# A decoder step on eight cores: sample caches loaded by converting transfers in one go, their output copies on another queue a period later

### What does this kernel compute?

```python
def _layer(h, ...):
    xn = _rmsnorm(h, ln_mix)
    zq, zf, zi, zg, sq, sk, sv = _split(xn @ w_in)
    o_hg, S_new = _hgrn2(zq, zf, zi, zg, lb, hg_norm, S0)     # recurrent state, 4 heads of 128 x 128
    if ck is None:                                            # prompt
        o_swa = _swa_prompt(q, k, v, sinks)
    else:                                                     # sample: 128 cached keys and values per sequence
        o_swa, k_buf, v_buf = _swa_sample(q, k, v, ck, cv, sinks)
    h = h + jnp.concatenate([o_hg, o_swa], axis=-1) @ w_out
    u = _rmsnorm(h, ln_mlp) @ w_up
    return h + jnp.square(jax.nn.relu(u)) @ w_down, S_new, k_buf, v_buf

def _swa_sample(q, k_new, v_new, ck, cv, sinks):
    kk = jnp.concatenate([ck, k_new], axis=1)                 # 128 + 8 positions
    vv = jnp.concatenate([cv, v_new], axis=1)
    ...
    return o, kk[:, -WB:], vv[:, -WB:]                        # the last 128 positions go out again
```

### What does the change do?

The four key and four value loads all go out when group 3's projections are set up. They are transfers from f32 memory straight into bf16 tiles; the casts on GpSimd are gone. The tile of converted keys now holds all 16 sequences and lies on the first two `T.S0` buffers. States 2 and 3 are requested ahead of the transposes, states 0 and 1 after them. The copies of the caches to the outputs move from the GpSimd queue in `back` (start of period 2) to the SP queue at the start of period 4. The scratch memory for GpSimd's transfer descriptors goes from 1024 to 2048 bytes per partition; the pool `M` gives up 1 KB.

```diff
-    nc = bass.Bass("TRN2", target_bir_lowering=False, dynamic_dma_scratch_size=1024)
+    nc = bass.Bass("TRN2", target_bir_lowering=False, dynamic_dma_scratch_size=2048)
...
-    MBYTES = 38 * 1024 + 256
+    MBYTES = 37 * 1024 + 256
...
-        T.ckb = sc.take([4, 128], BF16)
+        T.ckb = Buf(M[:, 0:2048].rearrange("p (s c) -> p s c", s=16))
+        T.ckb.al = tuple(T.S0[0:2])
+        for b_ in T.S0[0:2]:
+            b_.al = b_.al + (T.ckb,)
+        sc.spans.append((0, 4096, T.ckb))
...
-    def cache_load(T, c4):
-        k32, v32 = T.S0[2 * (c4 % 2)], T.S0[2 * (c4 % 2) + 1]
-        for b32, src in ((k32, ck_d), (v32, cv_d)):
-            P.dma(b32.ap.rearrange("p (s c) -> p s c", s=4), src[c4 * 4:(c4 + 1) * 4].rearrange("s k c -> k s c"),
-                  writes=[b32], sem="sc%d" % T.S0.index(b32), q="pool")
+    def cache_load(T):
+        for dst, src, sem in ((T.ckb, ck_d, "sck"), (T.cvb, cv_d, "scv")):
+            for c4 in range(4):
+                P.dma(dst.ap[:, c4 * 4:(c4 + 1) * 4, :], src[c4 * 4:(c4 + 1) * 4].rearrange("s k c -> k s c"),
+                      writes=[dst] if c4 == 0 else [], sem=sem, q="pool")
+            dst.w = (sem + "_pool", P.dcnt[sem + "_pool"])
...
     def sample_caches(T):
         for c4 in range(4):
-            k32, v32 = T.S0[2 * (c4 % 2)], T.S0[2 * (c4 % 2) + 1]
-            P.op("pool", ... tensor_copy of k32 into T.ckb)
-            P.op("pool", ... tensor_copy of v32 into a quarter of T.cvb)
-            yield W_SEQ
-            if c4 + 2 < 4:
-                cache_load(T, c4 + 2)
             bk = psum()
...
         def states():
+            load(2)
+            load(3)
             for w in sample_caches(T):
                 yield w
-            for seq in range(4):
-                load(seq)
+            load(0)
+            load(1)
             stage_a(0)
...
             if g == RIDE:
                 parts.append((T, [NT], None))
-                cache_load(T, 0)
-                cache_load(T, 1)
+                cache_load(T)
...
                 parts.append((T, [NT], [T.xs], T.hnT))
-                final_toks.append(P.dma(ks_d[:, 0:120, :], ck_d[:, 8:128, :], sem="kvc", q="pool"))
-                final_toks.append(P.dma(vs_d[:, 0:120, :], cv_d[:, 8:128, :], sem="kvc", q="pool"))
...
         for g in range(NG):
...
+            if g == RIDE + 1:
+                final_toks.append(P.dma(ks_d[:, 0:120, :], ck_d[:, 8:128, :], sem="kvc"))
+                final_toks.append(P.dma(vs_d[:, 0:120, :], cv_d[:, 8:128, :], sem="kvc"))
```

More of the change, by code:

```diff
@@ L1096, in sample_masks @@
                                         channel_multiplier=1, compare_op=ALU.is_ge, fill=0.0), [T.swm_c])
-    def cache_load(T, c4):
-        k32, v32 = T.S0[2 * (c4 % 2)], T.S0[2 * (c4 % 2) + 1]
-        for b32, src in ((k32, ck_d), (v32, cv_d)):
-            P.dma(b32.ap.rearrange("p (s c) -> p s c", s=4), src[c4 * 4:(c4 + 1) * 4].rearrange("s k c -> k s c"),
-                  writes=[b32], sem="sc%d" % T.S0.index(b32), q="pool")
+    def cache_load(T):
[4 more added lines that the diff above has]
+            dst.w = (sem + "_pool", P.dcnt[sem + "_pool"])
     def sample_caches(T):
         for c4 in range(4):
-            k32, v32 = T.S0[2 * (c4 % 2)], T.S0[2 * (c4 % 2) + 1]
[L1107 to L1111, removed]
-            yield W_SEQ
-            if c4 + 2 < 4:
-                cache_load(T, c4 + 2)
             bk = psum()
             bkb = bk.ap.bitcast(BF16)
-            P.op("pe", [lambda e, i=i: e.transpose(bkb[:, i * 128:(i + 1) * 128], T.ckb[:, i, :], C.ident[:, :])
+            P.op("pe", [lambda e, i=i: e.transpose(bkb[:, i * 128:(i + 1) * 128], T.ckb[:, c4 * 4 + i, :], C.ident[:, :])
                         for i in range(4)], reads=[T.ckb, C.ident], writes=[bk])
```

### Where does the old version spend its time?

How to read it: one execution, slowest core, us unless ns; L and a number is a source line. 1 busy time by engine, 2 the same in 40 slices (tenths; PEclk the granted TensorE clock), 3 DMA queues, 4 the chain that set the end, 5 groups by cost and what they waited for, 6 DMA issues and landing times.

```text
span 1717.8 us, 26635 instructions; the slowest of 8 cores (1700.8 to 1717.8 us)
## 1 busy us (share of the span) xinstructions
PE 1521.5 (89%) x8713; PEld 744.7 (43%) x8883; DVE 737.4 (43%) x1305; ACT 961.3 (56%) x1767; POOL 82.6 (5%) x150
## 2 busy tenths in 40 slices
PE   4785589959999985789899999999999999999997
PEld 2333244424444542344455554444444444444443
DVE  2256545514444352555354434544255425343222
ACT  4656557655655662455765556655675566554433
POOL 1000000000200011110000000000000000000000
PEclk9896699979999997899999999999999999999999
DMA  8786877964743447554364334743474334634541
GB/s 246 211 278 205 260 250 221 298 201 174 258 157 136 159 152 204 178 197 142 135 231 141 120 111 172 250 155 123 160 250 161 118 147 154 242 123 160 206 155 50
DMA packets 69127, 313.06 MB, mean 182 GB/s; under 512 B 7904, under 2 KB 17120, under 8 KB 45152
## 3 DMA queue, kind: packets, MB, share of 16 engines
q1 hardware_dynamic: 46608, 255.37, 44.7%
q0 software_dynamic: 13936, 51.78, 8.5%
q10 hardware_dynamic: 8448, 4.20, 0.9%
HBM read 264.13 MB, written 49.15 MB: 182 GB/s over the span
## 4 chain that ended last, share of the span: by engine, by line
PE 66%; ACT 11%; issue 8%; DMA 8%; DVE 6%; SPq 0%; ACTq 0%; POOL 0%; DVEq 0%; another core or an unknown queue 0%; POOLq 0%
PE pb L640 30%; PE pb L1249 22%; PE pb L1077 6%; DMA M<-wall 4%; ACT s_junk L611 2%; ACT s_rl L1231 2%; PE pb L647 2%; PE pb L629 1%; DVE XR L1253 1%; DMA wbf<-s_xt 1%; DVE U L794 1%; DMA ss<-M 1%; PE pb L950 1%; PE pb L900 1%; ACT L613 1%
## 5 line engine op out<-in xcount | busy, mean ns | idle before, releaser
L640 PE MATMUL pb<-s_hnT,s_wr 128*128 128x512 bf16 x2125 | 503.6, 384 | 9.8 <-DVE s_vS_all L771 1.7
L1249 PE MATMUL pb<-s_wr,s_aT 128*128 128x512 bf16 x1987 | 472.0, 383 | 31.1 <-ACT s_aT L1234 14.8
L640 PEld LDWEIGHTS pb<-s_hnT,s_wr 128*128 128x128 bf16 x2184 | 209.2, 99 | 250.4 <-issue 26.1
L1249 PEld LDWEIGHTS pb<-s_wr,s_aT 128*128 128x128 bf16 x2048 | 195.1, 98 | 265.8 <-issue 55.5
L1253 DVE TENSOR_TENSOR XR<-pb,XR 128x512 f32<-128x512 f32 x256 | 175.9, 689 | 215.5 <-PE pb L1249 209.1
L1231 ACT ACTIVATE s_rl<-pb 128x512 bf16<-128x512 f32 (+1 forms) x288 | 159.7, 554 | 164.9 <-PE pb L640 155.5
L640 PE MATMUL pb<-s_xnT,s_wr 128*128 128x512 bf16 x929 | 223.7, 390 | 30.4 <-DMA s_wr<-wbf 10.3
L1234 ACT ACTIVATE s_aT<-s_rl 128x512 bf16<-128x512 bf16 x256 | 161.2, 630 | 24.0 <-ACT s_rl L1231 0.7
L640 PEld LDWEIGHTS pb<-s_xnT,s_wr 128*128 128x128 bf16 x952 | 93.4, 100 | 141.4 <-issue 42.1
L1077 PE MATMUL pb<-s_wr,s_omT 128*128 128x512 bf16 x493 | 124.9, 393 | 10.7 <-ACT s_omT L927 9.5
L611 ACT ACTIVATE s_junk<-XR 128x1024 bf16<-128x1024 f32 x72 | 75.8, 1053 | 74.0 <-DVE XR L1253 65.5
(11 more groups left out here) (213 smaller groups left out, 1448.7 us busy)
## 6 DMA issues: line engine op xcount, KB each, us to landing
s_wr<-wbf SPq DMA_DIRECT2D x167, 1024.0 KB, 5.7
M<-wall SPq DMA_DIRECT2D x96, 512.0 KB, 8.6
wbf<-s_wr SPq DMA_DIRECT2D x19, 1024.0 KB, 8.8
y<-XR POOLq DMA_DIRECT2D x32, 512.0 KB, 3.9
s_xt<-x POOLq DMA_DIRECT2D x24, 512.0 KB, 5.8
XR<-x POOLq DMA_DIRECT2D x24, 512.0 KB, 7.4
wbf<-s_xt SPq DMA_DIRECT2D x20, 256.0 KB, 7.2
XR<-x SPq DMA_DIRECT2D x8, 512.0 KB, 13.1
```

The source lines that it names most:

```text
L640: P.op("pe", [lambda e, k=k: e.matmul(bk[0:ncols, 0:TB], lhsT=W[:, k, col0:col0 + ncols], rhs=srcT[:, k, 0:TB], start=(k == 0), stop=(k == ...
L1249: P.op("pe", [lambda e, f=f, B=B, j=j, W=W, bk=bk: e.matmul(bk[:, :], lhsT=B.aT[:, f, j * 128:(j + 1) * 128], rhs=W[:, f, :], start=(f == ...
```

### How long did it take before?

| what | value |
|---|---|
| time, median of 3 (lowest to highest) | 1733.08 us (1727.09 to 1734.77) |
| profiled execution, its own time | 1718.86 us |
| span of the slowest core (all cores) | 1717.8 us (1700.8 to 1717.8) |
| TensorE matmul busy | 1521.5 us (89%) |
| ScalarE, VectorE, GpSimd busy | 961.3, 737.4, 82.6 us |
| TensorE busy tenths, slices 15 to 18 (601 to 773 us) | 8 5 7 8 |
| granted TensorE clock, tenths, same slices | 9 7 8 9 |
| waits of TensorE in 620 to 860 us, the two longest groups | 14.7 and 7.8 us |

### Did it help?

Change in run time: -1.5%.

The time fell from 1728.8 us to 1703.1 us (medians). The ratio is 0.985, 95% interval 0.982 to 0.988, so 21 to 31 us were saved; the forecast was 16 us. The forecast started from 1733 us, the median of the first three runs of the kernel before; with two more the median is 1728.8 us. So of the 14 us between the 1717 us forecast and the measured time, 4 us lie in the start and 10 us in the saving. The profiled execution of after took 1703.14 us. The profiled execution of before, 1718.86 us, is shorter than its five timed runs (1720.7 to 1734.8 us), so the two traces show somewhat less difference than the timed runs. Times and ratios leave out executions in which one half of the chip ran at a lower granted clock.

A forecast was written before the change was run, and what follows sets the result against it. The prediction took TensorE, busy 89% of the span, to bound the kernel. It summed 1733 - 14.7 (cast wait) - 3 (lower clock) + 2 (copies among weights) = 1717 us, with 1704 to 1730 us in 8 of 10 cases.

The forecast's parts named there:

- The wait of 14.7 us: TensorE, at the cache transposes, waits 14.7 us for a cast on GpSimd; claimed to go entirely.
- A queue with no room behind the large copies: GpSimd's 27.68 us stand before the next cache reload, no operand awaited, read as its queue being full behind two output copies.
- The clock, 3 us: TensorE's matmuls at the lower granted clock (0.7 in the slice of the cast wait): estimated 3 us more saved.
- The state conversion "mostly stays": TensorE's 7.8 us wait for ScalarE's state conversion mostly remains, as states 0 and 1 are still requested after the transposes.
- The 2 us charged for the copies among the weights: Copies on the weights' queue: about four chunks ahead cover some 40 us against at most 43 us of copying; 2 us added.
- the way to slower: Only two weight chunks ahead: 23 us of copying show plus some 5 us low clock, about 1743 us; slower by over 0.5%: 0.10.
- the sum's first term: TensorE's wait for the cast at the cache transposes disappears with the casts, in-stage reloads and copies ahead: 14.7 us saved.

### Why was the prediction right in direction and too small?

**The main cause.** Two output copies of 960 KB each no longer run while the loads are under way on which TensorE waits. The gain lies in period 2. Period g is the stretch of the schedule in which the MLP of token group g runs, measured from the last output store of the period ahead to its own last one; in period 2 the sample's attention and recurrence run beside it. It took 241.8 us before and 222.9 us after, median of the cores; the neighbouring periods changed by 0.3 us or less. The copies ran at the start of period 2. Moving only them to period 4 gave 233.5 us. Loading the caches ahead of the period as well, by transfers that convert to bf16, gave 227.9 us, with the sample's chain still at eight steps of the interleaving (one for each of the four pairs of casts, one for each of the four groups of key transposes). Taking out the four steps of the casts gave 222.9 us. So 8.4, 5.6 and 5.0 us came from the copies' moment, from the early loads with more room, and from the shorter chain of steps, in this order. In the other order the copies weigh more: with the whole change but the copies left in place the period took 237.6 us, so that moving them was worth some 15 us there.

**The wait of 14.7 us.** The forecast took it, the longest wait of TensorE in the stretch, as the gain: TensorE met the key transposes while the cast for them stood on GpSimd behind a blocked reload. The mechanism was right. Moving the copies alone took that wait to 1.2 us or less on every core, with casts and reloads still in place. The size was the slowest core's; over the eight cores it was 8.6 to 14.7 us, 12.2 us on average, and idle fell by 10.9 us.

**"A queue with no room behind the large copies".** Room was short, but a reload held it and not the copies: with 1024 bytes of descriptor memory each reload started 0.3 to 0.4 us after the reload ahead had landed, with the copies in flight or without. The copies made that landing late, 28.1 us after the issue on the slowest core against 14.3 us with the copies moved. Room was worth about half of the wait: with twice the descriptor memory and no transfer moved, period 2 took 234.9 us, and the wait fell from 12.2 to 6.5 us on average, as the cast no longer stood behind a reload that could not be queued. The rest of the wait was for a reload that landed late beside the copies.

**The clock, 3 us.** TensorE's busy time in period 2 fell from 204.5 to 200.2 us, with the mean granted clock, median of the cores, up from 0.94 to 0.97 (two levels, 1.2 and 2.4 GHz, are mixed in such a mean). The size was near, by luck: the forecast tied it to the wait, and it did not come with it. With only the copies moved the wait was gone and the granted clock stood at 0.95, but busy time was 205.7 us; with the early loads as well it was 202.0 us.

**The state conversion "mostly stays".** Right: 4.7 to 7.8 us by core before, 3.6 to 6.1 us after, and with states 2 and 3 requested late again period 2 took 221.8 us.

**The 2 us charged for the copies among the weights, and the way to slower.** The forecast feared that copies on the weights' queue would leave TensorE without weights. Neither the 2 us nor the slower time came. Period 4 took 188.4 us against 188.7 us. The copies landed after 19.5 and 23.3 us, side by side and so within 24 us, where the forecast allowed up to 43 us for one after the other. The weights around them landed after 11.3 us, but no wait of TensorE for a weight is listed from 1060 to 1150 us on the slowest core, so the chunks loaded ahead covered it.

**The step that failed** is the sum's first term, "so 14.7 us go from TensorE", used as all that the removed casts and reloads were worth. The wait itself gave less, 12.2 us on average; what the term left at nothing gave the rest. The forecast listed the eight casts among what goes, but did not see that each pair of casts was also a step of the interleaving, so that the sample's chain lost four steps: putting empty steps back cost 5.0 us, with TensorE idle for 27.1 in place of 21.9 us and the first state store 46.3 us into the period in place of 30.7. Nor did it price the early loads beyond the wait. They gave 5.6 us, of which little was waiting (idle 27.9 to 27.1 us) and most was shorter busy time (205.7 to 202.0 us). The 2 us that the sum added for the copies did not come either.

**What stays open.** The 18.9 us of the median core do not reach the 26 us of the timed runs, though the longest period 2 of any core fell by 22.5 us and the interval begins at 21 us; the traced execution of before was one of the fastest. Why a shorter chain of steps leaves TensorE less idle is shown in part: its waits for ScalarE's exponentials of the prompt's attention scores fell from 4.1 to 0.7 us on average, the rest was not traced. What in the early loads shortened TensorE's busy time was not shown; the granted clock rose from 0.95 to 0.96 with them. The split of 8.4, 5.6 and 5.0 us holds for this order only, on one trace per kernel, whose cores spread by some 7 to 12 us; the timed runs do not resolve the last two parts.

### What carries over to other kernels?

A long transfer that nobody waits for is not free: ask which loads the program needs in the 25 us after it is started, on any queue, and start it where these have cover. When a wait is found, list what comes next on the same chain: with the reloads gone and the copies left, the wait moved to the state loads and most of the gain was lost. Instructions taken out of an interleaved chain also shorten the schedule, which has an effect of its own, here 5 us of 19.

### What did the runs show of the hardware?

The copies slowed loads of other queues. Windows of the kernel with the early loads and the copies in period 2, and of the whole change, both early in that period (length, busy time and count of PE, PEld, DVE, ACT, POOL; then granted clock, DMA share, GB/s):

```profile
645.00:665.00 20.00, 14.63 (x82) 6.97 (x81) 6.50 (x11) 11.49 (x23) 0.00 (x0) 0.87 0.98 237
```

```profile
640.00:660.00 20.00, 14.85 (x102) 7.80 (x100) 7.20 (x12) 13.52 (x27) 0.49 (x1) 0.95 0.98 329
```

The DMA engines are as busy in both, 0.98, but with the copies they moved 237 GB/s and without them 329, and the loads of states 0 and 1 took 16.1 and 3.2 us. The Trainium skill, page "DMA: Bandwidth & Descriptors", section "Issuing engines are not separate DMA queues", says that transfers started by ScalarE, SyncE or GpSimd run on the same 16 DMA engines and interleave. The trace agrees: the loads of states 0 and 1 on ScalarE's queue took 13 us longer with the copies on GpSimd's, and with the copies in period 4 period 2 was as short on GpSimd's queue (222.8 us) as on SyncE's (222.9 us).

Descriptor room limited how many of GpSimd's reloads were in flight, 256 KB each in runs of 512 bytes: one with 1024 bytes, three with 2048. A reload that found no room started 0.3 to 0.4 us after an earlier one had landed, and GpSimd's own computation stood behind it: in the kernel before a cast, whose data was there, ran only at 666.84 us, and with twice the memory the same cast ran at 641.02 us. The copies are not needed for this: with them moved GpSimd still stood 13.85 us, behind a reload that took 14.3 us to land.
